# A decoder trunk's experts: two of four read-backs moved behind the last scatter, SiLU as one ScalarE function, and x loaded ahead of the constants

### Which function is being tuned?

```python
SEQ, D_MODEL, DEPTH = 512, 1024, 2
N_EXPERTS, TOP_K, D_FF_EXPERT = 16, 2, 256
...
def hierarchical_moe(xn, w_rg, b_rg, w_re, b_re, w_g, w_u, w_d):
    ...
    y = jnp.zeros_like(t)
    for e in range(N_EXPERTS):
        hid = jax.nn.silu(t @ w_g[e]) * (t @ w_u[e])
        y = y + gates[:, e:e + 1] * (hid @ w_d[e])
    return y.reshape(b, s_len, d)

def reference(x, positions, ...):
    for l in range(DEPTH):
        xn = rms_norm(x, norm_mix[l])
        h = xn @ w_in[l]
        ...   # three attention branches, projections and gates
        x = x + jnp.sum(gates * proj, axis=2) @ w_out[l]
        x = x + hierarchical_moe(rms_norm(x, norm_ffn[l]), ...)
    return x
```

### What does the change do?

In both layers only the lower blocks 0 and 1 are read before the last scatter is waited for; the reads of lower blocks 2 and 3 stand between the higher ones, and VectorE's adding follows the same order. ScalarE evaluates SiLU where it evaluated tanh(z/2), VectorE's instruction that made (1 + tanh) * z is gone, and the factor 0.5 is gone from the gate weights. At the start SyncE loads two weight pieces, waits for x's second block, loads two more, waits for x's last block, and then loads the constants. The diff leaves out the lines that remove the semaphore `silu_half` from the lists.

```diff
--- before.py
+++ after.py
@@ -35,6 +35,7 @@
 N_SMALL = H + Q_LORA + KV_LORA + ROPE
 COL_GATE = COL_SMALL + N_SMALL
 LEAD = 2
+EARLY = 2
 NCH = 23
 RAW, HL = 4, 3
 BIAS_LEN = SEQ + P
...
@@ -662,8 +663,10 @@
 
             def last():
                 for n in range(NT):
-                    sp.wait_ge(x_first, of(x_first, n + 1))
+                    if n < EARLY:
+                        sp.wait_ge(x_first, of(x_first, n + 1))
                     sp.dma_start(back(n, 0), ytok_block(2, n)).then_inc(ovs[now[0]]["extra"], 16)
+                sp.wait_ge(ovs[now[0]]["added"], NT)
             overflow(sp, body, before, last)
 
         def overflow_pe(pe):
...
@@ -674,7 +677,7 @@
                 for j in range(4):
                     pe.wait_ge(ovs[now[0]]["lo"], 6 * c + j + 1)
                     gate_up(h_bank[0][:], xgT[0], j % 3, j).then_inc(ovs[now[0]]["used"], 1)
-                pe.wait_ge(ovs[now[0]]["hid"], 2 * c + 2)
+                pe.wait_ge(ovs[now[0]]["hid"], c + 1)
                 turn_hidden(ovs[now[0]]["hturned"])
                 pe.wait_ge(ovs[now[0]]["hT"], c + 1)
                 for q in range(2):
...
@@ -697,7 +700,7 @@
                 for j in range(3, 6):
                     hi(j)
                 act.wait_ge(ovs[now[0]]["used"], 6 * c + 4)
-                nc.scalar.activation(th, h_bank[0][:, 0:FF], ACT.Tanh, scale=0.5).then_inc(ovs[now[0]]["th"], 1)
+                nc.scalar.activation(th, h_bank[0][:, 0:FF], ACT.Silu).then_inc(ovs[now[0]]["th"], 1)
                 act.wait_ge(ovs[now[0]]["hturned"], c + 1)
                 nc.scalar.activation(hidden_T(0), hid_bank[:, 0:2 * P], ACT.Copy).then_inc(ovs[now[0]]["hhi"], 1)
                 act.wait_ge(ovs[now[0]]["used"], 6 * c + 5)
...
@@ -722,9 +725,6 @@
                 for j in range(3, 6):
                     lo(j)
                 dve.wait_ge(ovs[now[0]]["th"], c + 1)
-                nc.vector.scalar_tensor_tensor(out=th, in0=th, scalar=1.0, in1=h_bank[0][:, 0:FF], op0=ALU.add,
-                                               op1=ALU.mult).then_inc(ovs[now[0]]["hid"], 1)
-                dve.wait_ge(ovs[now[0]]["hid"], 2 * c + 1)
                 nc.vector.tensor_tensor(hid, th, h_bank[0][:, FF:], ALU.mult).then_inc(ovs[now[0]]["hid"], 1)
                 dve.wait_ge(ovs[now[0]]["hhi"], c + 1)
                 nc.vector.tensor_tensor(hidden_T(1), hid_bank[:, 0:2 * P], hidden_T(0).bitcast(F32), ALU.subtract)\
...
@@ -735,7 +735,8 @@
             def last():
                 dve.wait_ge(ovs[now[0]]["extra"], 16 * (NT + 1))
                 for n in range(NT):
-                    dve.wait_ge(x_first, of(x_first, n + 1))
+                    if n < EARLY:
+                        dve.wait_ge(x_first, of(x_first, n + 1))
                     add_back(n, 0).then_inc(ovs[now[0]]["added"], 1)
                 dve.wait_ge(ovs[now[0]]["added"], NT)
             overflow(dve, body, last=last)
...
@@ -784,12 +785,14 @@
             passed(pair_no(NE - 2, 3) + 1)
             sp.wait_ge(y_out[0], of(y_out[0], 16 * NE // 2))
             sp.wait_ge(y_out[1], of(y_out[1], 16 * (NE // 2 - 1)))
-            for n in range(NT):
+            for n in range(EARLY):
                 sp.dma_start(back(n, 0), ytok_block(0, n)).then_inc(back_in[n], 16)
             overflow_sp(sp, layer)
             for par in range(2):
                 sp.wait_ge(y_out[par], of(y_out[par], 16 * NE // 2))
             for n in range(NT):
+                if n >= EARLY:
+                    sp.dma_start(back(n, 0), ytok_block(0, n)).then_inc(back_in[n], 16)
                 sp.dma_start(back(n, 1), ytok_block(1, n)).then_inc(last_in[n], 16)
 
         def experts_pe(pe):
...
@@ -870,10 +873,10 @@
                     act.wait_ge(xg_turned, of(xg_turned, 2 * e + b + 1))
                     nc.scalar.activation(chunk_T(xgT[par], 0, b), xg_bank[b][:], ACT.Copy).then_inc(xgT_hi, 1)
 
-            def gate_tanh(e, par):
+            def gate_silu(e, par):
                 act.wait_ge(h_done, of(h_done, e + 1))
                 pos_wait(act, hid_ready, of(hid_ready, e))
-                nc.scalar.activation(th, h_bank[par][:, 0:FF], ACT.Tanh, scale=0.5).then_inc(th_ready, 1)
+                nc.scalar.activation(th, h_bank[par][:, 0:FF], ACT.Silu).then_inc(th_ready, 1)
 
             pair_hi(-1, 2, 1, -1)
             act.wait_ge(r_pair, of(r_pair, 1))
...
@@ -884,7 +887,7 @@
             pair_hi(-1, 3, 1, -1)
             pair_hi(0, 0, 0, 0)
             pair_hi(0, 1, 0, 0)
-            gate_tanh(0, 0)
+            gate_silu(0, 0)
             pair_hi(0, 2, 0, 0)
 
             def step(e, par, half):
...
@@ -901,7 +904,7 @@
                 if not end:
                     pair_hi(e, 4, par, half)
                     pair_hi(e, 5, par, half)
-                    gate_tanh(e + 1, 1 - par)
+                    gate_silu(e + 1, 1 - par)
                     if not is_const(e, NE - 2):
                         rows_hi(e + 2, par)
                     pair_hi(e + 1, 0, 1 - par, half + par)
...
@@ -928,9 +931,6 @@
             def silu(e, par):
 
                 dve.wait_ge(th_ready, of(th_ready, e + 1))
-                nc.vector.scalar_tensor_tensor(out=th, in0=th, scalar=1.0, in1=h_bank[par][:, 0:FF], op0=ALU.add,
-                                               op1=ALU.mult).then_inc(silu_half, 1)
-                dve.wait_ge(silu_half, of(silu_half, e + 1))
                 pos_wait(dve, hid_turned, of(hid_turned, e))
                 nc.vector.tensor_tensor(hid, th, h_bank[par][:, FF:], ALU.mult).then_inc(hid_ready, 1)
 
...
@@ -973,10 +973,12 @@
                 for i in range(LEAD):
                     split_lo(i, width_of(i))
                 now[0] = layer
-            for n in range(NT):
+            for n in range(EARLY):
                 add_first(n)
             overflow_dve(dve)
             for n in range(NT):
+                if n >= EARLY:
+                    add_first(n)
                 add_last(n)
                 if layer + 1 < DEPTH and n == NT - 2:
                     now[0] = layer + 1
...
@@ -1156,8 +1158,8 @@
             chain(ts(r1[:, 21, :], r1[:, 5, :], 1.0, None, ALU.add))
             chain(tt(r1[:, 22, :], r1[:, 21, :], r1[:, 20, :], ALU.mult))
             chain(nc.vector.reciprocal(r1[:, 23, :], r1[:, 22, :]))
-            chain(ts(r1[:, 24, :], r1[:, 23, :], 0.5, None, ALU.mult))
-            chain(tt(r1[:, 25, :], r1[:, 24, :], r1[:, 5, :], ALU.mult))
+            nc.vector.tensor_copy(r1[:, 24, :], r1[:, 23, :])
+            chain(tt(r1[:, 25, :], r1[:, 23, :], r1[:, 5, :], ALU.mult))
             swap, keep = r1[:, 14, :], r1[:, 15, :]
             chain(ts(keep, swap, -1.0, 1.0, ALU.mult, ALU.add))
             for k in range(2):
...
@@ -1277,8 +1279,12 @@
                 sp.dma_start(bias_a[16 * q:16 * (q + 1), :, :], skew(bias_dram, q)).then_inc(bias_in, 16)
 
             load_gcol(0)
-            for i in range(RAW):
+            for i in range(LEAD):
                 load_piece(i)
+            sp.wait_ge(last_in[1], 16)
+            for i in range(LEAD, RAW):
+                load_piece(i)
+            sp.wait_ge(last_in[NT - 1], 16)
             sp.wait_ge(set_ready, 1)
             sp.dma_start(relb[0:N_BUCKETS, :], t["rel_bias"]).then_inc(table_in, 16)
             sp.dma_start(hot, t["hot"]).then_inc(table_in, 16)
```

More of the change, by code:

```diff
@@ L318, in build @@
                  "pair_hi_ready", "pair_lo_ready", "pair_used", "h_done", "y_done", "xg_turned", "xgT_hi", "xgT_lo",
-                 "th_ready", "silu_half", "hid_ready", "hid_turned", "hidT_hi", "hidT_lo", "waits_passed",
+                 "th_ready", "hid_ready", "hid_turned", "hidT_hi", "hidT_lo", "waits_passed",
                  "x_first", "x_done", "scaled", "o_hi", "rows_grown", "logits_copied", "rank_copied", "r_ranked", "r_table",
@@ L336, in build @@
          r_ctl, wr_split, r_pair, experts_const, xn_out, pair_hi_ready,
-         pair_lo_ready, pair_used, h_done, y_done, xg_turned, xgT_hi, xgT_lo, th_ready, silu_half, hid_ready,
+         pair_lo_ready, pair_used, h_done, y_done, xg_turned, xgT_hi, xgT_lo, th_ready, hid_ready,
          hid_turned, hidT_hi, hidT_lo, waits_passed, x_first, x_done, scaled, o_hi, rows_grown,
@@ L370, in build @@
             "pair_lo_ready": 6 * NE, "pair_used": 3 * NE, "h_done": NE, "y_done": 2 * NE, "xg_turned": 2 * NE,
-            "xgT_hi": 2 * NE, "xgT_lo": 2 * NE, "th_ready": NE, "silu_half": NE, "hid_ready": NE, "hid_turned": NE,
+            "xgT_hi": 2 * NE, "xgT_lo": 2 * NE, "th_ready": NE, "hid_ready": NE, "hid_turned": NE,
             "hidT_hi": NE, "hidT_lo": NE, "x_first": NT, "x_done": NT, "rows_grown": 2 * NT, "rank_copied": 1,
```

### Where does the old version spend its time?

One profiled execution on the slowest core, in us unless ns is written; L12 is line 12 of the kernel. 1 busy time (PEld: TensorE's weight loads), 2 busy tenths in 40 slices (PEclk: granted clock), 3 DMA queues, 4 the chain that ended last, 5 costly groups with the idle time before them and its releaser, 6 DMA issues.

```text
span 1595.6 us, 22075 instructions
## 1 busy us (share of the span) xinstructions
PE 1458.1 (91%) x7652; PEld 1129.7 (71%) x7652; DVE 946.2 (59%) x1860; ACT 863.5 (54%) x1665; POOL 449.6 (28%) x638
## 2 busy tenths in 40 slices
PE   7999999999999995999699999999999999789993
PEld 5776777677767884777477767776777677667772
DVE  3555654544554447999754556645454535579995
ACT  4445655555443335888543555555554433568882
POOL 3414329310000025853004053284000000268110
PEclk9999999999999997999899999999999999989997
DMA  6722222141232366999575221221421332679995
GB/s 175 135 73 61 60 60 67 52 107 60 67 106 80 103 199 220 344 357 354 201 200 103 70 61 56 63 67 54 106 66 60 113 105 86 224 251 348 374 317 186
DMA packets 155382, 231.02 MB, mean 145 GB/s; under 512 B 20579, under 2 KB 89955, under 8 KB 155268
## 3 DMA queue, kind: packets, MB, share of 16 engines
q1 hardware_dynamic: 143780, 209.62, 42.6%
q0 software_dynamic: 10768, 17.80, 3.3%
q10 hardware_dynamic: 720, 2.16, 0.4%
HBM read 220.99 MB, written 29.69 MB: 157 GB/s over the span
## 4 chain that ended last, share of the span: by engine, by line
PE 67%; DVE 13%; issue 6%; ACT 6%; DMA 5%; POOL 3%; SPq 1%; ACTq 0%; POOLq 0%; DVEq 0%
PE bank L522 17%; PE bank L524 16%; PE bank L523 16%; PE bank L1511 4%; DVE xT L587 3%; PE bank L1496 3%; PE bank L1487 3%; PE bank L1489 2%; ACT xT L581 2%; DVE oT L925 1%; POOL rsq L2076 1%; DMA raw<-in_w_in_dram 1%; DMA ytok<-ac,prob 1%; PE bank L1543 1%; DMA rows<-ytok 1%
## 5 line engine op out<-in xcount | busy, mean ns | idle before, releaser
L522 PE MATMUL bank<-wh,xT 128*128 128x512 f32 (+1 forms) x960 | 401.1, 418 | 10.8 <-DVE gate_t L1922 4.6
L524 PE MATMUL bank<-wh,xT 128*128 128x512 f32 (+1 forms) x960 | 375.2, 391 | 0.0
L523 PE MATMUL bank<-wl,xT 128*128 128x512 f32 (+1 forms) x960 | 375.0, 391 | 0.0
L468 ACT ACTIVATE wh<-raw,gcol 128x512 fp32r<-128x512 f32 (+1 forms) x208 | 148.7, 716 | 222.5 <-PE bank L524 207.8
L475 DVE SCALAR_TENSOR_TENSOR wl<-raw,gcol,wh 128x512 fp32r<-128x512 f32 (+1 forms) x208 | 161.9, 779 | 156.6 <-ACT wh L468 149.2
L522 PEld LDWEIGHTS bank<-wh,xT 128*128 128x128 f32 x960 | 181.9, 189 | 78.9 <-issue 27.4
L524 PEld LDWEIGHTS bank<-wh,xT 128*128 128x128 f32 x960 | 181.5, 189 | 38.0
L523 PEld LDWEIGHTS bank<-wl,xT 128*128 128x128 f32 x960 | 182.5, 190 | 30.3 <-issue 1.4
L1649 ACT ACTIVATE prob<-prob,nmax 128x128 f32<-128x128 f32 (+3 forms) x192 | 107.2, 560 | 116.5 <-DVE nmax L1860 116.2
L1860 DVE CUSTOM_DVE_ANT_0 prob<-bank,mask 128x128 f32<-128x128 f32 (+3 forms) x128 | 60.6, 489 | 184.3 <-PE bank L1487 97.4
L2184 POOL TENSOR_TENSOR rows<-x_rows,ac 128x512 f32<-128x512 f32 x16 | 21.9, 1403 | 516.3 <-DVE x_rows L1931 516.3
(11 more groups left out here) (341 smaller groups left out, 2691.7 us busy)
## 6 DMA issues: line engine op xcount, KB each, us to landing
raw<-in_w_in_dram SPq DMA_DIRECT2D x192, 256.0 KB, 2.7
bqkv<-in_w_expert_gate_dram SPq DMA_DIRECT2D x64, 256.0 KB
bqkv<-in_w_expert_up_dram SPq DMA_DIRECT2D x64, 256.0 KB
bqkv<-in_w_expert_down_dram SPq DMA_DIRECT2D x32, 512.0 KB
q_c<-in_w_expert_gate_dram SPq DMA_DIRECT2D x64, 256.0 KB
q_c<-in_w_expert_up_dram SPq DMA_DIRECT2D x64, 256.0 KB
head_odd<-in_w_expert_down_dram SPq DMA_DIRECT2D x32, 512.0 KB
raw<-in_w_branch_dram SPq DMA_DIRECT2D x48, 256.0 KB, 2.5
```

The costliest lines, as they stand in the source:

```text
L468: nc.scalar.activation(wh[:, i % HL, 0:width], raw[:, i % RAW, 0:width], ACT.Copy, scale=piece_gain(i))\
L522: nc.tensor.matmul(out, lhs[0], rhs[0], start=start, stop=False)
L523: nc.tensor.matmul(out, lhs[0], rhs[1], start=False, stop=False)
L524: return nc.tensor.matmul(out, lhs[1], rhs[0], start=False, stop=stop)
```

### How long did it take before?

| | |
|---|---|
| time before, median of 3 runs | 1592.13 us (1589.91 to 1594.25) |
| the profiled execution's own time | 1597.52 us |
| its span | 1595.6 us |
| granted TensorE clock, mean | 0.968 |
| busy: PE, PEld, DVE, ACT, POOL | 91%, 71%, 59%, 54%, 28% |
| chain that ended last: PE, DVE, issue, ACT, DMA | 67%, 13%, 6%, 6%, 5% |
| first layer's scatter of expert 15 issued, last block of x finished | 787.0 us, about 805 us |

### Faster or slower?

Change in run time: -0.41%.

The kernel with the change took 1586.17 us, median of 12 executions (1583.61 to 1589.67), beside 1593.34 us of the kernel before (12 executions, 1588.04 to 1595.54): a ratio of 0.9959 with a 95% interval of 0.9945 to 0.9973. It is faster by 0.41%, about 6.5 us by the ratio and 7.2 by the medians, where 18 were forecast, and lies outside the forecast range.

The account below looks back on a forecast made before the run. It took VectorE in the expert steps, the last scatter at each layer's end and x's last block at the start as the bounds. 9 + 3 + 4 + 3.5 - 1.5 = 18 us, so 1574 us, range 1563 to 1585.

Parts of the forecast that it names:

- the activation: Expert steps: VectorE sets the pace; removing its combination, about 0.45 us, gives at most 14 us over 32 experts, taken as 9.
- the reads: Layer ends: two reads ahead make the last scatter 4 us earlier; gain 3 us at the last end, 4 between layers.
- the start: Kernel start: x's last block, landing after 11.5 us, gains 3.5 us with two weight pieces and the constants out of its way.
- table loads: On ScalarE: new table loads may cost 1.5 us in all.
- The slower kernel that the forecast named: Expert steps: table lacks the copy, two loads an expert, ScalarE about 8.4 to 11 us, kernel about 1603; slower: 0.03.

### Why was the prediction right in direction and wrong in size?

Of the 18 us that the forecast added up, the runs show about 5 for the activation (9 forecast), nothing measurable for the reads (7), about 0.5 to 1 for the start (3.5), and no cost of table loads (1.5). The step that failed outright is that of the reads; activation and start were sized too large.

**The main cause of the gain is the activation: 4.6 us with it alone.** With only the activation changed the kernel before became 0.29% faster (ratio 0.9971, 0.9957 to 0.9985). With the activation alone put back the changed kernel kept a gain of 0.09%, whose interval (0.998 to 1.0003) includes none; set against the changed kernel's ratio that makes the activation worth 5.1 us (about 2.2 to 8). The forecast of 9 us for it said that VectorE sets the step and that taking away 0.45 us a step would be worth up to 14 us. The mechanism was right, the size was off. One step of the kernel before, timeline:

```profile
706.05 0.38 ACT L876 ACTIVATE squares<-bank 128x256 f32<-128x256 f32 x1 [0.47 <-PE bank L524]
706.93 0.41 DVE L931 SCALAR_TENSOR_TENSOR squares<-squares,bank 128x256 f32<-128x256 f32 x1
707.38 0.42 DVE L935 TENSOR_TENSOR squares<-squares,bank 128x256 f32<-128x256 f32 x1
707.45 1.06 ACT L581 ACTIVATE xT<-q_c 128x1024 fp32r<-128x1024 f32 x1
707.72 1.28 DVE L925 TENSOR_TENSOR oT<-bank,oT 128x512 fp32r<-128x512 f32 x2
708.92 4.86 DVE L587 TENSOR_TENSOR xT<-q_c,xT 128x1024 fp32r<-128x1024 f32 x4
710.28 0.47 PE L522 MATMUL bank<-xT,oT 128*128 128x512 f32 x1 [0.65 <-DVE xT L587]
716.29 0.38 ACT L876 ACTIVATE squares<-bank 128x256 f32<-128x256 f32 x1 [0.47 <-PE bank L524]
```

And of the kernel after:

```profile
702.22 0.39 ACT L879 ACTIVATE squares<-bank 128x256 f32<-128x256 f32 x1 [0.49 <-PE bank L525]
703.09 0.41 DVE L935 TENSOR_TENSOR squares<-squares,bank 128x256 f32<-128x256 f32 x1
703.42 1.28 DVE L928 TENSOR_TENSOR oT<-bank,oT 128x512 fp32r<-128x512 f32 x2
703.63 1.06 ACT L582 ACTIVATE xT<-q_c 128x1024 fp32r<-128x1024 f32 x1
704.72 1.22 DVE L588 TENSOR_TENSOR xT<-q_c,xT 128x1024 fp32r<-128x1024 f32 x1
706.09 0.47 PE L523 MATMUL bank<-xT,oT 128*128 128x512 f32 x1 [0.30 <-DVE xT L588]
706.15 1.23 DVE L588 TENSOR_TENSOR xT<-q_c,xT 128x1024 fp32r<-128x1024 f32 x1 [0.21 <-ACT xT L582]
712.10 0.38 ACT L879 ACTIVATE squares<-bank 128x256 f32<-128x256 f32 x1 [0.48 <-PE bank L525]
```

From one activation to the next the work goes round a ring: ScalarE's activation, VectorE's part, the gate and up products, and the next activation. From the first product to the next activation it is 6.01 us in both. From the activation to the first product it is 4.23 us before (706.05 to 710.28) and 3.87 after: 0.36 of the 0.45 us removed. VectorE had been late behind ScalarE: the high part of the first weight pair was ready at 708.51 us (707.45 and 1.06) and VectorE came to it at 708.92. Now it is ready at 704.69 and VectorE takes it at 704.72, and where VectorE had worked off four weight pairs without a break, it now stops 0.21 us for ScalarE behind the first. So about 0.33 us a step is left, some 4.5 us a layer where nothing else intervenes. That the sum of TensorE's work does not set the step is shown by leaving out 0.9 us of its down products in each: the step stayed at 9.9 us and its wait for VectorE grew from 2.9 to 11.7 us in 100. Its gate and up products do stand on the ring, and no run shortened them.

**What else took from the activation's gain.** A third engine became late. In layer one GpSimd places overflow rows and also issues the next layer's gains; with the shorter step it fell behind, TensorE waited 1.41 us for gathered rows, and one step took 12.1 us in place of 9.9. With those loads moved behind that work all steps took at most 10.3 us and layer one's experts 144.7 us in place of 147.0. Its size differs between traces of kernels with the new activation, from about 0.7 us over two steps to 3 us in one. I had not looked at GpSimd, 8.7 to 9.7 of 10 us busy there in the kernel before. Besides, executions with the new function take 2.3 us outside the span and those without it 1.8 to 2.0 (1589.87 against 1587.9 with the activation put back, 1583.73 against 1581.4 with it). The traces of the experts give 8.3 us for the activation alone (149.5 + 149.3 less 145.5 + 145.0), and all twelve such stretches with the new function took 144.7 to 147.9 us where the four with the old one took 149.2 to 149.5; the times give 4.6 (2.4 to 6.9). GpSimd's delays in other executions and the 0.4 us are part of that gap; the rest is not settled.

**The new tables cost nothing, where 1.5 us were allowed.** ScalarE loads the function's table once a layer, 1283 ns, ahead of the first activation, and in both kernels 35 us pass from the router's first square to that activation in layer one (34.97 and 34.99). One more load, back to the old table, stands in layer two's attention at 874.47 us, and the two traces are 6.3 us apart at the splits on either side of it. The slower kernel that the forecast named, with two loads an expert, did not come (its price of 1603 us does not follow from its own figures either: 0.8 us more in each of 32 steps, less 10.5 for reads and start, makes about 1607): the copy is evaluated with the same table. The Trainium skill, "ScalarE: Activation LUTs", section "Table sets: the hidden batching unit", says that cheap functions such as copy lie in every set; the trace agrees, with 2 loads for 32 activations and all copies between them. The Trainium skill, "ScalarE: Activation LUTs", section "What ACT_TABLE_LOAD costs", also has every function run at the same rate, and the trace agrees: 385 ns against 383 (medians of 32).

**The reads: 7 us forecast, nothing measured.** The forecast said that with two reads ahead in place of four the last scatter would be done 4 us earlier, and that most of this would reach the end. The first half was right: at the kernel's end the scatter let the reads go 4.4 us after its issue, not 9.2, and over the traces it was 3.2 to 4.7 us behind two reads of 512 KB, 7.7 to 9.2 behind four. But with the four reads put back ahead of it the kernel took 1585.53 us against 1586.17, which leaves room for a gain of about 2.6 us and not for 7. The step that failed is the one from the release to the end: the two reads taken from ahead of the scatter, 1 MB, are moved behind it, into the time that counts. Chain of waits from layer one's last scatter, before and then after:

```profile
787.04 7.91 DMA ytok<-ac,prob
...
795.87 6.42 DMA rows<-ytok
```

```profile
781.16 4.64 DMA ytok<-ac,prob
...
788.19 8.65 DMA rows<-ytok
```

The scatter is 3.3 us shorter and the read behind it on the chain 2.2 us longer. The last block was finished 17.0 us after the scatter, where it had been 18.4 (798.15 less 781.16, and 805.40 less 787.04). In this pair of traces the clock took most of the rest between the layers. Windows of the kernel after, and of the kernel before:

```profile
798.00:800.00 2.00, 1.79 (x9) 1.79 (x10) 2.00 (x5) 0.60 (x1) 0.00 (x0) 0.50 1.01 416
800.00:802.00 2.00, 2.00 (x7) 1.57 (x7) 2.00 (x4) 1.78 (x3) 0.00 (x0) 0.55 1.03 420
```

```profile
804.00:806.00 2.00, 2.00 (x12) 1.65 (x10) 2.00 (x4) 1.03 (x3) 0.00 (x0) 0.67 1.05 427
806.00:808.00 2.00, 2.00 (x13) 1.59 (x12) 2.00 (x4) 2.00 (x5) 0.00 (x0) 1.00 1.03 420
```

Before, TensorE turned the four blocks close together at 1.2 GHz and began layer two's products at 806.47, when 2.4 GHz had just been granted. After, it turned the first two blocks 3.4 us earlier, stood still twice for the other two (0.72 and 1.41 us), and its first products, from 799.83 on, still ran at 1.2 GHz. Of 3.4 us at the first block, 1.4 were left at the last one and 0.4 at the ninth split of layer two. Over all traces that split came 40.7 to 43.2 us behind the scatter with two reads ahead and 41.4 to 43.7 with four, so the reads cannot be told from the rest there. At the kernel's end, where no products follow, the traces show more: 21.1, 22.2, 22.1 and 21.5 us from the last scatter with two reads ahead (20.5 with a third of the down products left out as well), 23.8, 22.8 and 23.2 with four, about 1.5 us. A gain of this size the times can neither show nor exclude.

**The start: 3.5 us forecast, 0.5 to 1 found in the traces.** The forecast took the constants and two weight pieces for the reason why x is late. From 2 to 9 us, queues of the kernel before and of the kernel after:

```profile
q10 hardware_dynamic: 467, 1.39, 54.8%
q1 hardware_dynamic: 1332, 0.55, 31.7%
```

```profile
q10 hardware_dynamic: 394, 1.30, 51.7%
q1 hardware_dynamic: 1300, 0.52, 30.1%
```

x's queue (q10) moved 1.39 and 1.30 MB, the other 0.55 and 0.52: the half megabyte of the two pieces that stayed ahead fills that queue's share by itself, and what was taken away had been waiting behind it. The Trainium skill, "DMA: Bandwidth & Descriptors", section "Queues, rings and completion order", says that an engine takes packets from its queues in turn; that both queues moved data side by side, in nearly the same proportion in both traces, fits this and does not show the turns. So the last block landed 10.61 us after its issue in place of 11.47. Of those 0.9 us 0.5 were left at the fourth split, and 0.5 us is what the two traces differ by until the first unequal stretch of clock at 130 us. The first products ran at half clock (0.43 us apart, where they are 0.23 at full clock), but that is not shown to be the reason: another trace with the new start, whose clock was full there, has the ninth split at the same 36.0 us. Over all traces the last block landed at 12.7 to 13.4 us with the new start (six traces) and at 14.1 with the old (two), and the 31st split began at 101.8 to 103.4 and at 103.4 and 104.0, leaving out two with the new start whose clock fell at 35 us (104.8 and 104.9). Two kernels that differ in the start alone took 0.9955 (0.994 to 0.997) of the time before with the new start and 0.9971 (0.9957 to 0.9985) with the old: 2.5 us, give or take about 3.3, which decides nothing.

### What carries over to other kernels?

Where engines hand work round a ring, removing an instruction from the slowest of them gives only what the next one leaves: compare, at each hand-over, how long the next engine's result had already been ready, and look at engines that are busy outside the ring too, GpSimd here, since a shorter step gives them less time. A transfer that is released earlier is worth what the last piece behind it gains, not the first, so follow the last block to its first product. And before a smaller load is credited with freeing a queue, count the bytes that its queue really moved in the stretch that matters.

### What did the runs show of the hardware?

In its dense work TensorE's granted clock fell to half for short stretches, three to six times in each of the eight traces, and where it was measured each cost 1.3 to 1.6 us at the splits behind it. None of the 31 falls came out of unbroken work: each began near the end of a pause of TensorE of 1.6 to 2.5 us (from 0.4 us before its end to 1.6 us after). Nearly all of these pauses stand at the same places in every trace, but the same pause brought a fall in one execution and none in another, as that of 2.04 us at about 292 us, with a fall in two traces of eight. Two single traces of the same code can so differ by some us, and a difference of 7 us between kernels has to be read from medians and from stretches between equal events, not from two spans: here the spans said 14.2.
